# Hybrid encoder layer with PEER experts: later key transposes, redistributed dot products and a new schedule of row fetches

### Which function is being tuned?

```python
def peer(h, w_query, sub_keys, expert_down, expert_up):
    q = (h @ w_query).reshape(B, S, PEER_HEADS, 2, half)
    s1 = jnp.einsum('bshd,kd->bshk', q[..., 0, :], sk[0])
    s2 = jnp.einsum('bshd,kd->bshk', q[..., 1, :], sk[1])
    v1, i1 = lax.top_k(s1, PEER_TOPK)          # 16 of 128 keys, 8 heads
    v2, i2 = lax.top_k(s2, PEER_TOPK)
    cand = (v1[..., :, None] + v2[..., None, :]).reshape(B, S, PEER_HEADS, 256)
    top_s, top_pos = lax.top_k(cand, PEER_TOPK)
    expert_idx = jnp.take_along_axis(cand_idx, top_pos, axis=-1)
    gates = jax.nn.softmax(top_s, axis=-1)
    ...
        u = jnp.take(expert_down, idx, axis=0)
        act = jax.nn.gelu(jnp.einsum('td,ted->te', hx, u))
        vv = jnp.take(expert_up, idx, axis=0)
        return jnp.einsum('te,ted->td', act * g, vv)
```

### What does the change do?

The transposes, and ScalarE's wait for them with the copy of the keys, move from after the third down unit of turn 8 to after the fourth. Of the dots between `top_ready` and the transposes, six instead of five stand before `sel_ready`, and four instead of five behind it. The table of the units after which fetches are issued is replaced: both have 84 entries. Entries 0 to 3 go from 8, 8, 9, 9 to 9, 9, 10, 10; several of 7 to 22 are one lower than before; from 45 on most are higher, entries 60 to 65 going from 60, 60, 61, 63, 63, 64 to 62, 62, 63, 65, 65, 66 and entries 66 to 75 from 65, 65, 67, 67, 69, 69, 70, 70, 71, 72 to 67, 67, 69, 69, 72, 72, 73, 73, 74, 74.

```diff
@@ -133,7 +133,6 @@
-SELECT_AT = 3
@@ -142,14 +141,14 @@
-DOTS_EXP, DOTS_SELECT, DOTS_START = 5, 5, 4
+DOTS_EXP, DOTS_SELECT, DOTS_START = 6, 4, 4
 DOTS_EARLY = (PH - 1) * DOTS_DECODE + (PH - PLAIN_HEADS) * DOTS_HEAD + DOTS_EXP + DOTS_SELECT
-EARLY_FETCH = (8, 8, 9, 9, 11, 11, 13, 14, 14, 15, 15, 16, 17, 17, 20, 21, 21, 22, 23, 24, 25, 27, 28, 29, 30, 30,
-               31, 31, 32, 33, 33, 36, 36, 37, 37, 38, 40, 40, 42, 43, 45, 45, 46, 46, 47, 47, 49, 49, 51, 51, 52,
-               52, 53, 55, 55, 57, 57, 58, 58, 59, 60, 60, 61, 63, 63, 64, 65, 65, 67, 67, 69, 69, 70, 70, 71, 72,
-               72, 73, 73, 74, 74, 75, 76, 77)
+EARLY_FETCH = (9, 9, 10, 10, 11, 11, 13, 13, 14, 14, 15, 16, 16, 17, 20, 20, 21, 21, 22, 24, 24, 26, 27, 29, 30, 30, 31,
+               31, 32, 33, 33, 36, 36, 37, 37, 38, 40, 40, 42, 43, 45, 45, 46, 46, 47, 48, 49, 49, 52, 52, 53, 53, 54,
+               55, 56, 58, 59, 59, 60, 60, 62, 62, 63, 65, 65, 66, 67, 67, 69, 69, 72, 72, 73, 73, 74, 74,
+               75, 75, 76, 76, 77, 77, 77, 78)
@@ -739,7 +738,7 @@
-                if c == SELECT_AT:
+                if c == STEP // 2:
                     sc.wait_ge(selT_done, 1)
@@ -1079,7 +1078,7 @@
-            for c in range(SELECT_AT):
+            for c in range(STEP // 2):
                 down(FIRST_Z, c)
             pe.wait_ge(s12_ready, 2 * PH)
             pe.wait_ge(sel_ready, 1)
@@ -1088,7 +1087,7 @@
-            for c in range(SELECT_AT, STEP):
+            for c in range(STEP // 2, STEP):
                 down(FIRST_Z, c)
```

### Where does the old version spend its time?

The page is one execution under the profiler, slowest core; times in us unless marked ns, Lnnn a source line. Parts: engine busy times, 40 slices in busy tenths (PEclk is TensorE's granted clock), DMA queues, the critical chain, the costliest instruction groups (busy, mean ns, idle before and its releaser), DMA issues.

```text
span 2048.6 us, 28851 instructions
## 1 busy us (share of the span) xinstructions
PE 2004.1 (98%) x10177; PEld 1766.1 (86%) x10177; DVE 1383.2 (68%) x2243; ACT 803.5 (39%) x1074; POOL 1197.6 (58%) x650
## 2 busy tenths in 40 slices
PE   6999999999999999999999999999999999999997
PEld 5888888887887788999999999999888888888875
DVE  6333333333732399799997877873799888888846
ACT  5231222233543333333333665665434333333342
POOL 3342425243245233878887555555889888888821
PEclk9999999999999999999999999999999999999998
DMA  5222323243223322889898778888999999999911
GB/s 192 83 88 82 99 71 105 72 132 87 79 84 110 107 81 83 281 304 324 317 323 305 269 296 302 300 300 303 338 364 385 386 362 357 362 364 362 336 51 41
DMA packets 167334, 455.00 MB, mean 222 GB/s; under 512 B 13264, under 2 KB 62416, under 8 KB 165456
## 3 DMA queue, kind: packets, MB, share of 16 engines
q1 hardware_dynamic: 58032, 209.04, 29.8%
q0 software_dynamic: 36864, 134.23, 17.1%
q10 hardware_dynamic: 72352, 110.64, 15.8%
HBM read 396.71 MB, written 54.53 MB: 220 GB/s over the span
## 4 chain that ended last, share of the span: by engine, by line
PE 79%; DVE 13%; issue 2%; POOL 2%; DMA 2%; ACT 1%; ACTq 0%; DVEq 0%; POOLq 0%; SPq 0%
PE bank L839 24%; PE bank L841 24%; PE bank L840 24%; PE bank L1069 4%; DVE xT L1184 2%; DMA xT<-peer_down,scr 2%; POOL w_lo L444 2%; PE bank L937 1%; DVE scr L1466 1%; PE bank L1019 1%; DVE scr L1446 1%; DVE scr L1451 1%; DVE b_lo L1562 1%; DVE scr L1450 1%; PE bank L1004 1%
## 5 line engine op out<-in xcount | busy, mean ns | idle before, releaser
L444 POOL TENSOR_TENSOR w_lo<-raw,w_hi 128x1024 fp32r<-128x1024 f32 x390 | 938.0, 2413 | 737.1 <-ACT w_hi L490 733.7
L839 PE MATMUL bank<-h_hi,w_hi 128*128 128x384 f32 (+1 forms) x1552 | 560.9, 361 | 3.1 <-DVE h_lo L1398 3.1
L841 PE MATMUL bank<-h_hi,w_lo 128*128 128x384 f32 (+1 forms) x1552 | 549.0, 354 | 0.0
L840 PE MATMUL bank<-h_lo,w_hi 128*128 128x384 f32 (+1 forms) x1552 | 549.0, 354 | 0.0
L490 ACT ACTIVATE w_hi<-raw 128x1024 fp32r<-128x1024 f32 x390 | 407.5, 1057 | 194.7 <-PE bank L841 69.3
L839 PEld LDWEIGHTS bank<-h_hi,w_hi 128*128 128x128 f32 x1552 | 292.6, 188 | 24.5 <-DVE h_lo L1398 4.7
L841 PEld LDWEIGHTS bank<-h_hi,w_lo 128*128 128x128 f32 x1552 | 292.3, 188 | 21.3
L840 PEld LDWEIGHTS bank<-h_lo,w_hi 128*128 128x128 f32 x1552 | 292.7, 189 | 19.9
L839 PE MATMUL bank<-w_hi,b_hi 128*128 128x512 f32 x768 | 298.9, 389 | 0.3 <-DVE b_lo L1562 0.3
L841 PE MATMUL bank<-w_hi,b_lo 128*128 128x512 f32 x768 | 298.8, 389 | 0.0
L840 PE MATMUL bank<-w_lo,b_hi 128*128 128x512 f32 x768 | 298.8, 389 | 0.0
(11 more groups left out here) (182 smaller groups left out, 2569.7 us busy)
## 6 DMA issues: line engine op xcount, KB each, us to landing
raw<-weights SPq DMA_DIRECT2D x390, 512.0 KB, 4.5
act_scratch<-scr ACTq DMA_DIRECT2D x64, 384.0 KB, 4.8
gate_scratch<-scr ACTq DMA_DIRECT2D x12, 2048.0 KB, 8.1
scr<-gate_scratch ACTq DMA_DIRECT2D x22, 768.0 KB, 8.4
scr<-act_scratch ACTq DMA_DIRECT2D x22, 768.0 KB, 13.1
xT<-gate_scratch ACTq DMA_DIRECT2D x10, 768.0 KB, 8.1
xT<-act_scratch ACTq DMA_DIRECT2D x10, 768.0 KB, 12.9
scr<-scr ACTq DMA_DIRECT2D x20, 128.0 KB, 2.6
```

Of the source, the lines that this page charges most:

```text
L444: return nc.gpsimd.tensor_tensor(w_lo[:, s, :], raw[:, s % RAW, :], w_hi[:, s, :].bitcast(F32), ALU.subtract)
L839: nc.tensor.matmul(out, a_hi, c_hi, start=first, stop=False)
L840: nc.tensor.matmul(out, a_hi, c_lo, start=False, stop=False)
L841: return nc.tensor.matmul(out, a_lo, c_hi, start=False, stop=last)
```

### What were the times without the change?

| | |
|---|---|
| median of 3 runs | 2049.44 us (2049.38 to 2050.34) |
| the profiled execution | 2050.34 us, span 2048.6 us |
| TensorE busy | 2004.1 us, 98% |
| VectorE, ScalarE, GpSimd busy | 1383.2, 803.5, 1197.6 us |
| one low half on GpSimd (`w_lo`, L444) | 2413 ns mean, x390 |
| one high half on ScalarE (`w_hi`, L490) | 1057 ns mean, x390 |
| issue of a fetch of down rows (L464) | 952 ns mean, x128 |
| one dot (L1184) | 1212 ns mean, x128; idle before them 31.9 us, 31.7 of it for the fetched rows |
| granted clock of TensorE over the span | 0.992 |

### What did the forecast say?

TensorE was taken to bound the down stage. Terms of +7 us (late gates), +4 (earlier dots fetched later, delayed scores) and +3 (late one-hots, clock) summed to +14, giving 2063.5 us, range 2055 to 2072.

### Did it help?

New time over old: 1.0112, so slower.

The changed kernel took 2071.55 us (median of 4 runs, 2070.81 to 2073.53) against 2049.41 us for the kernel before beside it: 22.1 us slower, ratio 1.0112 with a 95% interval of 1.0099 to 1.0126. The profiled execution took 2071.32 us with a span of 2069.5 us, 20.9 us more than before.

A forecast was written before the change was run, and what follows sets the result against it.

The forecast's parts named there:

- The saving from the later transposes: TensorE at the transposes: one more down unit (about 4.16 us) ahead of them would, left there, save some 4 to 6 us.
- the forecast's time for only this: Strongest opposite case: fetch schedule shifts VectorE's chain, gates ready by 1098.6, only the saving stands; about 2044 us; faster 0.05.
- Dots 70 and 71 wait for unit 72: Before the gates: rows fetched after unit 72's low half, gates ready at 1109.8, TensorE idles about 11 us, not 4.33: +7.
- The early entries of the table (0 to 69) delay the scores and a gelu: Dots 60 to 65 fetched two units later; dot 63 at 1077 delays scores, ScalarE and unit 66 by 3 to 4 us: +4.
- The scatter: After the transposes: fetches at units 73 to 77 follow ScalarE's restart, first one-hots late, each new stop lowers the clock: +3.

### Why the forecast had the direction and two of its chains right and the sum too small

The forecast was +14 us (2063.5, range 2055 to 2072). The kernel took 2071.55 us against 2049.41: +22.1 us, 1.6 times the forecast change and at the upper end of the range.

The main cause is the new table of fetch positions, not the moved transposes or the redistributed dots. With the old table and everything else of the change the kernel took 2047.77 us against 2049.27, 1.5 us faster; with the new table it was 22.1 us slower than before. GpSimd issues a fetch only after the low half of the weight unit that the table names, and that half comes after ScalarE's high half. The table put almost all fetches from 48 on one to three units later, the last ones onto halves that ScalarE makes only after waits of its own. TensorE ended up idle 19.8 us here instead of 4.3, in four stops instead of one.

**The saving from the later transposes: right.** The forecast said that one more down unit before the transposes (4.16 us) would remove the 4.33 us of idle and the low clock after it, 4 to 6 us. Moving them alone gave 2043.97 us against 2049.27, 5.3 us; the forecast's time for only this was 2044.

**Six dots instead of five ahead of the gates: not in the forecast as a cost of its own.** With the old table, moved transposes and the six and four dots the kernel took 2047.77 us, 3.8 us more than with moved transposes alone. The sixth dot put the last product of the gates at 1097.84 instead of 1096.99, where it ran beside a subtraction of GpSimd and took 3.26 us instead of 1.29. So 3.8 of the 5.3 us were given back. What the sixth dot costs under the new table was not tried.

**Dots 70 and 71 wait for unit 72: right, size right.** The forecast counted on ready gates at 1109.8 and about 11 us of idle, +7 us net. With these fetches at unit 72, the earlier ones where they were and rows 72 to 76 fetched right behind them, TensorE waited 10.6 us and the kernel was 6.2 us slower than before. In the changed kernel, putting only these two back to unit 69 took off 7.6 us (22.1 us over before became 14.5).

**The early entries of the table (0 to 69) delay the scores and a gelu: the mechanism right, the path to it partly wrong, the size low.** The forecast said that dot 63, its rows fetched two units later, would run at 1077 instead of 1070.70, and that this would put unit 66 back by 3 to 4 us, worth +4 us. Dot 63 ran at 1074.62, 3.9 us late, without a wait of its own; the delay was made earlier. The largest piece lies at dot 48, whose rows are fetched after unit 52 instead of 51: it waited 4.39 us and ran 3.3 us late, at 1021.31 instead of 1018.02. The two other kernels with the new early entries show that wait too (3.67 and 4.48 us), those with the old ones 0.16 to 1.61 us. Dots 56 and 58 waited 1.12 and 2.53 us more; shorter products behind them gave some 2 us back. The exponential ran at 1088.53, 4.1 us late, TensorE waited 2.17 us for gelu 64 and then ran at the low clock, and the gelu of unit 66 came at 1098.09 instead of 1094.44, 3.7 us late, as was forecast. The whole term measured 6.2 us: the changed kernel took 2071.55 us, and with entries 0 to 69 of the table put back 2065.31 us. Part of the rest is flight: fetch 70 took 8.6 us from issue to use (1102.16 to 1110.80), where the forecast took 6.9 and the kernel with the early entries put back had 6.5.

**The scatter: the step that failed.** The forecast gave +3 us for late one-hots and further drops of the clock. It measured 9 to 10 us: 2065.31 us with fetches 72 to 83 at units 73 to 78 and 2055.88 us with 72 to 76 at unit 72 and the others where they were, both with fetches 70 and 71 after unit 72 and the early entries old. Fetches 72 and 73 now follow the low half of unit 73. Its high half stands behind the copy of the transposed keys in ScalarE's order, so they could start only at 1121.72, 6.8 us after the gates, and the dot at 1126.62 had waited 11.41 us. VectorE must do four such dots (72 to 75) before the first one-hot and five more (76 to 80) before the fourth. The second stop follows from the first: fetch 80 moved from unit 74 to unit 77, ScalarE makes the high half of unit 77 after it has copied the first, late result of the scatter (1140.29), and dot 80 waited 2.60 us for its rows. TensorE started again at 1139.04 after 1.96 us and at 1152.62 after 2.81 us, and both times lost some 1.7 us afterwards at the low clock: 4.8 + 3.4 = 8.2 us by these rows. The forecast named the chain and did not follow it from fetch to fetch; "late for the scatter" was put in as a flat 3 us for two waits and two clock drops.

**The clock.** A stop of 2.0 us was enough for the granted clock to fall to its lower level, 1.2 GHz: it was 1.00 up to the restart at 1139.04 and 0.50 from 1140 to 1143, and down matmuls started every 0.32 us instead of every 0.173 us, for about 3.5 us. By the Trainium skill, page "TensorE: Matmul & The Clock Gate", section "Wait — 56ns, not 53.3ns?", matmuls start N / 1.2 GHz apart on the cold array and N / 2.4 GHz + 2.5 ns apart on the warm one. For 384 columns that is 320 ns and, as an estimate from the page, 162.5 ns; the trace agrees with the first and shows 173 ns for the second, and the measured figure is the one used here.

In the forecast's own terms, all against the kernel before, +7, +4 and +3 us came out as +6.2 us for the gates (-1.5 for the change without its table and +7.7 for fetches 70 and 71), +6.1 for entries 0 to 69 (22.1 - 16.0) and +9.8 for fetches 72 to 83 (16.0 - 6.2), in all 22.1 us: the sum closes because each term is the step from one measured kernel to the next. The last two depend on their order: with the early entries first they cost 7.5 us, fetches 72 to 83 then 8.5 us. What in the early entries makes the scores late, entry by entry, was not tried.

### What carries over to other kernels?

When a transfer's issue is tied to a step of another engine's queue, price a moved issue by what that queue waits for ahead of the step, and follow the chain to every consumer of the moved transfers, not only to the first: here the second group of consumers cost more than the first. Count each separate stop of TensorE as its idle time plus the stretch at the low clock behind it (some 1.7 us here, after stops of 2.0, 2.2 and 2.8 us), so that several short stops cost more than one long stop of the same sum. Where a wait and a unit of other work are nearly equal (4.33 and 4.16 us here), swapping the two is a gain by itself, and worth taking without anything else.

### What did the runs show of the hardware that was not expected?

A small VectorE product can take as long as a GpSimd operation beside it. The last product of the gates takes 0.69 us (128x512, two operands in SBUF) where GpSimd is idle, in the changed kernel. In three others it overlapped a 2.4 us subtraction of GpSimd and ended 0.56 us after the end of it each time: at 1098.59 after 1098.03 in the kernel before (0.72 us long), at 1098.28 after 1097.72 with the transposes moved alone (1.29 us long), and at 1101.10 after 1100.54 with the old table and the rest of the change (3.26 us long, though recorded as starting 0.34 us ahead of the subtraction). In a fourth, where the subtraction ended 0.03 us after the product had started, it took the plain 0.69 us. That is most of why the last of these kernels is 1.5 us faster than before and the one with the transposes moved alone 5.3 us. Operations of 0.2 us show the same: a 128x64 one that took 0.18 us in the kernel before took 2.24 us in the changed kernel, ending at 1077.99 beside a subtraction that ended at 1077.93. The Trainium skill, page "SBUF — State Buffer", section "SBUF: two separate sides", says that VectorE with two SBUF inputs and GpSimd take a shared port pair as an exclusive lock for a whole instruction. The trace agrees for the gates' product, by the ends just given. The page gives the pair to whichever starts first; the recorded starts of the 3.26 us case do not bear that out.

The time from the issue of a fetch of 128 rows to its use differed much at nearly the same DMA traffic: 6.5 us for fetch 70 at 272 GB/s in one kernel and 8.6 us at 266 GB/s in another. Why is not shown.
